# Token-major value products with 512 moving columns, turned first values, and unsplit keys in an eight-stage transformer kernel

## The diff under test

The values of the MLA and HGRN mixers are made by a new function: it takes a weight tile of eight 128-column blocks of one row block of the weights, moves four blocks (512 columns) at once against one block of 128 tokens, and keeps eight accumulators, four token blocks by two column halves, in the eight PSUM banks until the last row block. It waits for all eight banks at its start. The MLA values now come before the MLA keys in the stream, and the HGRN values are taken out after the exponentials of the decay and no longer between them. The first block's 128 values are made feature-major like the other projections, get their bias in ScalarE's copy, and are turned by four TensorE transposes in the first attention unit. The key scores use the unsplit float32 keys from the ring buffer, one matmul where there were two; the two ring slots are refilled after the scores.

```diff
@@ -51,7 +51,7 @@
 
 
 PARTS = [("w_in", 18), ("w_v", 1), ("w_out", 8), ("w_query", 16), ("keys", 2), ("up", NKEY), ("down", NKEY)]
-PARTS += [("dqkv", 6), ("uq", 4), ("uk", 2), ("uv", 2), ("w_o", 8)]
+PARTS += [("dqkv", 6), ("uq", 4), ("uv", 2), ("uk", 2), ("w_o", 8)]
 for _i in range(2):
     if _i:
         PARTS += [("hgrn_in", 16), ("hgrn_v", 8), ("hgrn_gate", 8), ("hgrn_o", 8)]
@@ -64,7 +64,7 @@
 
 
 PRODUCTS = [("w_in", 19), ("w_out", 8), ("w_query", 16), ("keys", 16), ("up", NKEY)]
-PRODUCTS += [("dqkv", 6), ("uq", 16), ("uk", 8), ("uv", 8), ("w_o", 8), ("ffn_in0", 2 * FF), ("ffn_down0", 8),
+PRODUCTS += [("dqkv", 6), ("uq", 16), ("uv", 8), ("uk", 8), ("w_o", 8), ("ffn_in0", 2 * FF), ("ffn_down0", 8),
              ("ple_gate0", 8), ("ple_proj0", 8), ("hgrn_in", 32), ("hgrn_o", 8), ("ffn_in1", 2 * FF),
              ("ffn_down1", 8), ("ple_gate1", 8), ("ple_proj1", 8)]
 PROD = {}
@@ -77,6 +77,12 @@
 NORMS = [("norm1", KC), ("heads", KC), ("norm2", KC), ("final", KC), ("cq", 2), ("ckv", 2), ("mix0", KC), ("ffn0", KC),
          ("hgrn", HEADS), ("mix1", KC), ("ffn1", KC)]
 SUMMED = dict(NORMS)
+
+
+EASED = {}
+for _name, _at in (("uv", 0), ("hgrn_in", 16)):
+    for _q in range(2):
+        EASED[PROD[_name] + _at + 8 + _q] = 2 + PROD[_name] + _at + (PROD[_name] + _at + _q) % 2 + 1
 NUMBER = {_name: _i for _i, (_name, _) in enumerate(NORMS)}
 NSQ = {}
...
         TMPH = 16
         PQ, PKD, PB_, PCG, PU, PV = 24, 28, 30, 34, 38, 42
-        ATT, Z, MIX = 43, 47, 52
+        ATT, Z, MIX, VT = 43, 47, 52, 68
         PROBS, PT = (60, 62), (64, 66)
         zv = A[:, Z:Z + 5, :].rearrange("p a t -> p (a t)")[:, 0:4 * (T + 2)].rearrange("p (c t) -> p c t", c=4)
         STAGE = 16
@@ -358,8 +365,23 @@
                 mm(out_, lh, rl, start=False, stop=False)
                 return first, mm(out_, ll, rh, start=False, stop=stop)
 
-            def linear(name, operand, kb=8, by_token=False, tiles=None, first=0, count=None,
-                       mean_of=None):
+            def by_token(tiles, operand, kb, p0):
+
+                pe.wait_ge(bank_free, 2 + p0)
+                for k in range(kb):
+                    wh, wl = tile_in(FIRST[tiles] + k)
+                    pe.wait_ge(lo_ready, SPL[operand] + k + 1)
+                    for j in range(2 * TB):
+                        r, f = slice(j // 2 * P, j // 2 * P + P), slice(j % 2 * 4, j % 2 * 4 + 4)
+                        right = tuple(x[:, f, :].rearrange("p b n -> p (b n)") for x in (wh, wl))
+                        begun, last = three(ps[:, j, :], (hi(operand, k)[:, r], lo(operand, k)[:, r]), right, k == 0,
+                                            k == kb - 1)
+                        if j == 0:
+                            begun.then_inc(tiles_started, 1)
+                        if k == kb - 1:
+                            last.then_inc(product_ready, 1)
+
+            def linear(name, operand, kb=8, tiles=None, first=0, count=None, mean_of=None):
 
                 t0 = FIRST[tiles or name]
...
@@ -368,29 +390,21 @@
                 body = max(SPLIT, 2 * pad // 8)
                 per = body * 8 // pad
 
-                def some(t0, p0, i, np_):
+                def some(t0, p0, i, np_, eased={}):
                     for q in range(np_):
                         p = p0 + q
-                        pe.wait_ge(bank_free, i * per + p + 1)
-                        for tb in range(TB if by_token else 1):
-                            for b in range(kb):
-                                s, w = divmod(q * pad + b, 8)
-                                new = w == 0 and tb == 0
-                                if new:
-                                    tile_in(t0 + s, i * body)
-                                wh, wl = (x[(t0 + s) % SPLIT][:, w, :] for x in (whi, wlo))
-                                xh, xl = hi(operand, b), lo(operand, b)
-                                if p == p_first and tb == 0:
-                                    pe.wait_ge(lo_ready, SPL[operand] + b + 1)
-                                out_ = ps[:, p % 2, :]
-                                left, right = (wh, wl), (xh, xl)
-                                if by_token:
-                                    r = slice(tb * P, (tb + 1) * P)
-                                    out_ = ps[:, p % 2, r]
-                                    left, right = (xh[:, r], xl[:, r]), (wh, wl)
-                                begun, last = three(out_, left, right, b == 0, b == kb - 1)
-                                if new:
-                                    begun.then_inc(tiles_started, 1)
+                        pe.wait_ge(bank_free, i * per + eased.get(p, p + 1))
+                        for b in range(kb):
+                            s, w = divmod(q * pad + b, 8)
+                            if w == 0:
+                                tile_in(t0 + s, i * body)
+                            wh, wl = (x[(t0 + s) % SPLIT][:, w, :] for x in (whi, wlo))
+                            if p == p_first:
+                                pe.wait_ge(lo_ready, SPL[operand] + b + 1)
+                            begun, last = three(ps[:, p % 2, :], (wh, wl), (hi(operand, b), lo(operand, b)), b == 0,
+                                                b == kb - 1)
+                            if w == 0:
+                                begun.then_inc(tiles_started, 1)
                         last.then_inc(product_ready, 1)
                 loops = n // per
                 if mean_of:
@@ -410,12 +424,14 @@
                     mean(KC - 2)
                     mean(KC - 1).then_inc(mean_ready, 1)
                 elif loops > 1:
-                    with pe.Fori(0, loops) as i:
+                    if p0 in EASED:
+                        some(t0, p0, 0, per, EASED)
+                    with pe.Fori(int(p0 in EASED), loops) as i:
                         some(t0, p0, i, per)
                     if n > loops * per:
                         some(t0 + loops * body, p0 + loops * per, 0, n - loops * per)
                 else:
-                    some(t0, p0, 0, n)
+                    some(t0, p0, 0, n, EASED)
 
             def sums(name):
...
@@ -478,7 +494,7 @@
             ada_columns(1)
             pe.wait_ge(ada_ready, 2)
             linear("w_in", "norm1", count=18)
-            linear("w_in", "norm1", by_token=True, tiles="w_v", first=18, count=1)
+            linear("w_in", "norm1", tiles="w_v", first=18, count=1)
             pe.wait_ge(consts_ready, 1)
 
 
@@ -498,13 +514,16 @@
 
             pe.wait_ge(bank_free, 2 + PROD["w_in"] + 6)
             win_scores(0)
-            pe.wait_ge(bias_ready, 1)
             for u in range(UNITS):
                 n, kv = divmod(u, 2)
                 if u + 1 < UNITS:
                     win_scores(u + 1)
                 if u == 0:
                     pe.wait_ge(bank_free, 2 + PROD["w_in"] + 19)
+                    for tb in range(TB):
+                        r = slice(tb * P, (tb + 1) * P)
+                        last = nc.tensor.transpose(ps[:, 6, r], A[:, VT, r], ident[:])
+                    last.then_inc(v_turned, 1)
                 elif u % 2 == 0:
                     ada_columns(u // 2 + 1)
                 ada_sum(4 + u)
@@ -522,6 +541,8 @@
                 pe.wait_ge(pt_taken, u + 1)
                 if u:
                     pe.wait_ge(o_taken, u)
+                else:
+                    pe.wait_ge(v_taken, 1)
                 ptv = A[:, PT[u % 2]:PT[u % 2] + 2, :].rearrange("p a (h k) -> p (a h) k", h=4)
                 for g in range(4):
                     h = WIN_ORDER[g]
@@ -541,7 +562,8 @@
 
 
             for t in range(2):
-                wh, wl = (x[:].bitcast(F32) for x in tile_in(FIRST["keys"] + t))
+                tile_in(FIRST["keys"] + t)
+                raw = ring[(FIRST["keys"] + t) % RING]
                 for tb in range(TB):
                     for f in range(2):
...
@@ -551,10 +573,9 @@
                         for j in range(4):
                             hh = t * 8 + f * 4 + j
                             q = A[:, STAGE + hh, tb * P:(tb + 1) * P]
-                            begun = mm(ps[:, p % 2, j * P:(j + 1) * P], q, wh[:, f * 4 + j, :], start=True, stop=False)
-                            last = mm(ps[:, p % 2, j * P:(j + 1) * P], q, wl[:, f * 4 + j, :], start=False, stop=True)
+                            last = mm(ps[:, p % 2, j * P:(j + 1) * P], q, raw[:, f * 4 + j, :], start=True, stop=True)
                             if tb == 0 and f == 0 and j == 0:
-                                begun.then_inc(tiles_started, 1)
+                                last.then_inc(tiles_started, 1)
                         last.then_inc(product_ready, 1)
 
 
@@ -645,8 +666,9 @@
             sums("cq")
             sums("ckv")
             linear("uq", "cq", kb=2)
+            by_token("uv", "ckv", 2, PROD["uv"])
             linear("uk", "ckv", kb=2)
-            linear("uv", "ckv", kb=2, by_token=True)
```

(50 more changed lines are left out.)

## The computation

```python
# first block: v is 128 of the 2304 columns of proj, with a bias
proj = h @ w_in + b_in
v = proj[..., o2:o3].reshape(bsz, s_len, N_KV_HEADS, HEAD_DIM)
...
# expert layer
q = (hf @ w_query).reshape(t, PEER_HEADS, D_KEY)
s1 = jnp.einsum('thd,hnd->thn', q[..., :D_HALF], peer_keys1)
s2 = jnp.einsum('thd,hnd->thn', q[..., D_HALF:], peer_keys2)
v1, i1 = lax.top_k(s1, PEER_TOPK)
...
# latent attention: 256 -> 8 heads x (128 keys + 128 values)
kv = (c_kv @ w_ukv).reshape(B, S, H, MLA_NOPE + MLA_V)
k_nope, v = kv[..., :MLA_NOPE], kv[..., MLA_NOPE:]
...
# HGRN2: 1024 -> 4 x 1024
proj = x @ w_in
v = proj[..., 2 * H * DK:2 * H * DK + H * DV].reshape(B, S, H, DV)
gate = proj[..., 2 * H * DK + H * DV:]
```

## The kernel as it stood

| what | value |
|---|---|
| time, median of 3 runs | 3727.29 us (3724.88 to 3727.53) |
| profiled execution, its own time | 3725.38 us |
| its span | 3723.5 us |
| mean granted TensorE clock | 0.964 |
| TensorE busy | 3556.8 us (96%) |
| TensorE weight loads busy | 2841.9 us (76%) |
| GpSimd busy | 1946.0 us (52%) |
| VectorE busy | 1747.3 us (47%) |
| ScalarE busy | 752.2 us (20%) |

### Profiler output for the unedited kernel

How to read it: one execution, slowest core, us unless ns; L and a number is a source line. 1 busy time by engine, 2 the same in 40 slices (tenths; PEclk the granted TensorE clock), 3 DMA queues, 4 the chain that set the end, 5 groups by cost and what they waited for, 6 DMA issues and landing times. The chain is left out here.

```text
span 3723.5 us, 47412 instructions
## 1 busy us (share of the span) xinstructions
PE 3556.8 (96%) x16684; PEld 2841.9 (76%) x16684; DVE 1747.3 (47%) x3023; ACT 752.2 (20%) x1291; POOL 1946.0 (52%) x1172
## 2 busy tenths in 40 slices
PE   8988999999999999999999888999989999999998
PEld 4735888888888888888886756688867989578885
DVE  1033057768595567777774223422033547342203
ACT  2122112212112111111111222321032232232103
POOL 3403554555555566666665403566645353356663
PEclk9998999999999999999999869999999999899999
DMA  4421233535354565565552101222322110122231
GB/s 177 145 110 45 90 113 116 211 121 211 123 185 148 195 245 190 191 202 191 190 191 93 62 5 51 73 96 96 102 68 85 57 40 7 51 79 96 96 101 62
DMA packets 141138, 438.29 MB, mean 118 GB/s; under 512 B 13568, under 2 KB 13696, under 8 KB 136832
## 3 DMA queue, kind: packets, MB, share of 16 engines
q1 hardware_dynamic: 82512, 301.68, 23.8%
q10 hardware_dynamic: 58544, 135.55, 10.5%
HBM read 367.97 MB, written 69.21 MB: 117 GB/s over the span
## 5 line engine op out<-in xcount | busy, mean ns | idle before, releaser
L1727 POOL TENSOR_SCALAR whi<-ring 128x1024 fp32r<-128x1024 f32 x519 | 563.8, 1086 | 1672.4 <-issue 1000.5
L1729 POOL TENSOR_TENSOR wlo<-ring,whi 128x1024 fp32r<-128x1024 f32 x519 | 1311.6, 2527 | 43.2
L357 PE MATMUL ps<-norm_hi,whi 128*128 128x512 f32 x1296 | 553.4, 427 | 15.0 <-DVE norm_lo L1152 13.5
L359 PE MATMUL ps<-norm_hi,wlo 128*128 128x512 f32 x1296 | 509.0, 393 | 0.0
L358 PE MATMUL ps<-norm_lo,whi 128*128 128x512 f32 x1296 | 507.3, 391 | 0.0
L357 PE MATMUL ps<-mixed_hi,whi 128*128 128x512 f32 x1024 | 398.4, 389 | 2.7 <-DVE mixed_lo L1458 2.7
L358 PE MATMUL ps<-mixed_lo,whi 128*128 128x512 f32 x1024 | 398.3, 389 | 0.0
L359 PE MATMUL ps<-mixed_hi,wlo 128*128 128x512 f32 x1024 | 398.3, 389 | 0.0
L1454 DVE TENSOR_TENSOR A<-A 128x512 f32<-128x512 f32 x128 | 355.5, 2777 | 21.3 <-DMA A<-gate_map 20.5
L357 PE MATMUL ps<-mix_hi,whi 128*128 128x512 f32 x768 | 304.2, 396 | 18.4 <-DVE mix_lo L1152 18.4
L358 PE MATMUL ps<-mix_lo,whi 128*128 128x512 f32 x768 | 302.7, 394 | 0.0
(11 more groups left out here) (337 smaller groups left out, 5676.1 us busy)
## 6 DMA issues: line engine op xcount, KB each, us to landing
ring<-stream SPq DMA_DIRECT2D x519, 512.0 KB, 3.3
gelu_map<-A ACTq DMA_DIRECT2D x128, 256.0 KB, 2.0
gate_map<-A ACTq DMA_DIRECT2D x16, 2048.0 KB, 11.7
A<-gelu_map ACTq DMA_DIRECT2D x128, 256.0 KB, 3.3
A<-gate_map ACTq DMA_DIRECT2D x32, 1024.0 KB, 6.5
A<-ada_w SPq DMA_DIRECT2D x12, 2048.0 KB, 8.5
X<-x_in SPq DMA_DIRECT2D x1, 2048.0 KB, 17.4
out<-X SPq DMA_DIRECT2D x8, 256.0 KB, 2.0
```

Of the source, the lines that this page charges most:

```text
L357: first = mm(out_, lh, rh, start=start, stop=False)
L359: return first, mm(out_, ll, rh, start=False, stop=stop)
L1727: g.tensor_scalar(h[:], raw[:], 1.0, 0.0, ALU.mult, ALU.add).then_inc(whi_ready, 1)
L1729: g.tensor_tensor(rest[:], raw[:], h[:].bitcast(F32), ALU.subtract).then_inc(split_ready, 1)
```

## Forecast, written ahead of the run

TensorE was taken to bound the kernel wherever the change acts. Savings of 41 + 28 + 14 + 5 = 88 us, plus 4 us for the attention's clock, gave 3635 us, range 3616 to 3656.

## Measured

The kernel now needs 2.3% less time.

The changed kernel takes 3636.64 us (median of 4, 3635.03 to 3641.29); the kernel before took 3726.09 us beside it (median of 4, 3723.5 to 3727.53). The ratio is 0.9771, 95% interval 0.9747 to 0.9794: 89 us faster. The profiled execution spans 3635.4 us against 3723.5, 88.1 us less, at a mean granted clock of 0.969 against 0.964; TensorE is busy for 3467.8 us instead of 3556.8.

A forecast was written before the change was run, and what follows sets the result against it.

The forecast's parts named there:

- the four products: HGRN values, MLA values, keys and first values together: 41 + 28 + 14 + 5 = 88 us less, all on TensorE's path.
- HGRN values: HGRN stage: 768 narrow matmul records become 192 wide, 43 us less, some 2 us given back waiting for eight banks.
- MLA values: MLA stage: 192 narrow records (41 us, half clock) become 48 wide (11 us, full clock); 29 us less, minus 1 for banks.
- Keys: Key scores: the split pair took 28.6 us; one unsplit matmul each halves that, 14 us less.
- First values: First block: 96 narrow records (10.7 us) become 24 wide (5.4 us); transposes fall into the wait for modulation weights.
- Attention: MLA attention: dense wide products ahead may let it begin at full clock; 4 us counted, at most 15.
- The feared case: MLA attention entered sooner stays at half clock through the following 100 us; about 3734 us; slower overall given 0.02.

## Review

### Why the prediction was right

Forecast were 92 us: 88 from the four products, all on TensorE's path, and 4 from the clock at the start of the attention, which gave 3635 us. Measured were 89 us (88.1 between the two profiled executions) and 3636.64 us. The main cause of the outcome: TensorE is the engine that the stages wait for, and the values were made by matmuls with 128 moving columns, which cost 0.112 us each at full clock where one with 512 columns costs 0.226 us and does four times the work. Of the 88.1 us some 50 are this width (41 in the HGRN values, 9 in the MLA values), 15 are the halved key products, and 19 to 20 are the clock in the MLA values. That the total came so close is in part luck: the terms for the first values and for the attention were 5.4 us too large together, the others 1.5 us too small, and the kernel before stood at the longer of its two lengths. Point by point, a record being one matmul as the trace lists it:

- **HGRN values, forecast 41 us (86 to 43, less 2 for the wait for eight banks).** Measured 41.1 us. Width is the cause and not the eight accumulators or the later evacuation. With only the width put back to 128 columns one execution took 3677.7 us, 41 us more than the changed kernel, and three took 75 to 80 us more still, the traced one at half clock. With the banks also begun in another order, so that no wait stands ahead of the values, they took 86 us at full clock and the kernel 3675 us, 39 us more. That the elementwise work still fits held too: TensorE's longest wait from these values to the end of the gate products is 1.2 us.
- **What a narrow record costs, taken as a rate and not explained.** With 256 columns a record took 0.119 us, hardly more than the 0.112 us with 128, and 384 of them 46 us against 43 us for 192 wide ones. So a floor for each matmul stands at about 0.11 us at full clock, and 128 columns lie under it. Its likely owner, argued and not shown, is the weight load, which is busy for 44.00 of 44 us there, for 85.84 of 86 us with 128 columns, and for 33 of 40 us with 512. The Trainium skill, TensorE: Matmul & The Clock Gate, section LDWEIGHTS (loading the stationary operand), gives a load's time in ns as its columns divided by 1.2, whatever the contraction; for 128 columns that makes an estimate of 107 ns. The 0.112 and 0.119 us from record to record at full clock lie near it, the 0.213 us at half clock do not, and the trace's own load records last 0.19 us each and overlap, so no run here shows that figure as the length of a load.
- **MLA values, forecast 28 us.** Measured 28.4 us, but these are two gains. Wide instead of narrow at full clock is worth 9 us (with narrow values in the new place the kernel took 3645.6 us, and they ran at full clock). The other 19 to 20 us are the clock: in the profiled execution before, the 192 narrow records ran at 0.50 (0.213 us each), and in an execution of 3705.34 us at 1.00 (21 us in all). The forecast took the row at half clock for what the kernel before always does. In the four executions it was measured against (3723.5 to 3727.5 us) that fits, by luck: against the kernel's short executions, 8 of the 16 seen later, the same change is worth some 68 us (3705 - 3637). What in the change keeps the clock up here stays open: the values now come ahead of the keys and not behind them, and TensorE's pause right ahead of them is 0.7 us where it was 1.7.
- **Keys, forecast 14 us.** Measured 14.8 us: 128 records in the place of 256, at 0.116 us each against 0.112, so the products themselves went from 28.6 to 14.8 us, and about 1 us of the share lies elsewhere in that stage. No run put the split keys back alone; the figures are those of the two profiles.
- **First values, forecast 5 us; of this term too little reached the end of the stage.** As forecast, the attention began 4.6 us earlier (161.19 instead of 165.81 us) and the four transposes fit into the wait for the modulation weights, but 1.2 us were left at its output product. What the forecast left out is the clock behind: the eight blocks of modulation products in that attention took 64.1 us instead of 61.0, because four of them instead of three met a fallen clock. The timeline before, of the blocks that differ (start, length, engine, line, operation; a block at full clock takes 7.03 us):

```profile
173.84 8.55 PE L454 MATMUL ps<-A,cs 128*1 128x512 f32 x16 [1.78 <-DMA A<-ada_w]
...
201.06 8.60 PE L454 MATMUL ps<-A,cs 128*1 128x512 f32 x16
...
254.98 8.72 PE L454 MATMUL ps<-A,cs 128*1 128x512 f32 x16
```

  and after:

```profile
169.27 9.47 PE L470 MATMUL ps<-A,cs 128*1 128x512 f32 x16 [1.36 <-DMA A<-ada_w]
...
196.62 9.44 PE L470 MATMUL ps<-A,cs 128*1 128x512 f32 x16
...
225.21 8.72 PE L470 MATMUL ps<-A,cs 128*1 128x512 f32 x16
...
253.35 8.39 PE L470 MATMUL ps<-A,cs 128*1 128x512 f32 x16
```

  In the traces of four further kernels with the same first stage the eight blocks summed to 62.3, 64.6, 64.9 and 59.9 us, and in the second trace of the kernel before to 59.4, so this loss moves by several us from one execution to the next.
- **Attention, forecast 4 us for a start at full clock.** Measured 2.4 us: the clock began at full, held for 5 us, then stood at 0.5 for 38 us. The feared case, half clock through the following 100 us too, with a time of 3734 us, did not come: the clock was 1.00 from 2155 us on.

### What to carry to other kernels

Divide the length of an unbroken stretch by its matmul records before judging a product: where the weight loads are busy all the time and the moving operand is narrow, more moving columns for each load can be nearly free. Here 256 columns cost 0.119 us where 128 cost 0.112; 512 cost 0.226, and still halve the price of a column against 128. Choose which operand moves so that its width is large, even if it takes more accumulators. And look at the granted clock of the stretch that a change removes, in more than one execution: a part of the gain may be a state of the clock that the kernel is not always in.

### What the runs showed of the hardware that was not expected

- A short wait can go with half clock through a long narrow stretch. With 768 back-to-back 128-column records behind a wait of 1.2 us, three of four executions took 75 to 80 us longer than the fourth, and the traced one of them ran at half clock for 158 us (0.213 us a record); with the wait moved away, all six executions took 3674 to 3678 us, and the traced one ran at 1.00 throughout. The six ran on another chip and in another order of the banks, so that the wait alone decides it is likely and not shown.
- The same wait ahead of 512-column records left the clock at 1.00 in the traced execution. Wide records brought a fallen clock back within 4 us, behind those narrow ones and in the MLA values of another trace, where it had fallen behind a wait of 1.8 us; 158 us of unbroken narrow records did not bring it back.
- The kernel before had two lengths, about 3705 and 3727 us, set by the clock in its MLA values (41 us at half clock, 21 at full). A pause of 1.7 us stands ahead of them in both traces, and only in one did the clock fall; why one execution falls and another does not stays open. So does the weight load as the owner of the 0.11 us floor: no run took the loads away.
